# Differential attention: five score banks written by halves, one bank for the products, bias tiles loaded first

**Profiler page.** The page is one execution under the profiler, slowest core; times in us unless marked ns, Lnnn a source line. Parts: engine busy times, 40 slices in busy tenths (PEclk is TensorE's granted clock), DMA queues, the critical chain, the costliest instruction groups (busy, mean ns, idle before and its releaser), DMA issues. The chain is left out here.

```text
span 2512.7 us, 29091 instructions
## 1 busy us (share of the span) xinstructions
PE 2284.7 (91%) x11596; PEld 1867.8 (74%) x11596; DVE 1441.7 (57%) x2138; ACT 701.4 (28%) x862; POOL 746.1 (30%) x439
## 2 busy tenths in 40 slices
PE   5999987997889999999999989889965898999986
PEld 3887875676667888888888878778845686878875
DVE  4665435894648887677765663329881424731223
ACT  4104412675122222222222223224124322111121
POOL 0212220112517656655662221110000541221240
PEclk8999988999989999999999996899978998999998
DMA  6596421333113333333332111252236322111111
GB/s 244 209 304 183 125 93 52 109 111 134 43 42 97 111 104 105 116 113 113 113 119 73 51 42 67 76 160 83 96 98 197 146 114 70 51 42 51 42 51 67
DMA packets 108303, 264.98 MB, mean 105 GB/s; under 512 B 9415, under 2 KB 52839, under 8 KB 105065
## 3 DMA queue, kind: packets, MB, share of 16 engines
q1 hardware_dynamic: 105172, 258.04, 31.1%
q10 hardware_dynamic: 3000, 5.15, 0.6%
HBM read 222.79 MB, written 57.13 MB: 111 GB/s over the span
## 5 line engine op out<-in xcount | busy, mean ns | idle before, releaser
L2342 POOL TENSOR_TENSOR w_lo<-w_staged,w_hi 128x1024 fp32r<-128x1024 f32 x66 | 162.5, 2462 | 371.6 <-ACT w_hi L2437 371.5
L233 POOL TENSOR_TENSOR w_lo<-w_staged,w_hi 128x1024 fp32r<-128x1024 f32 (+1 forms) x34 | 83.2, 2449 | 254.8 <-ACT w_hi L200 254.7
L1263 PE MATMUL ps_in<-h_hi,w_hi 128*128 128x512 f32 x400 | 126.6, 398 | 9.4 <-DVE h_lo L648 9.1
L1255 POOL TENSOR_TENSOR w_lo<-w_staged,w_hi 128x1024 fp32r<-128x1024 f32 x23 | 58.1, 2527 | 229.1 <-ACT w_hi L1242 229.1
L366 POOL TENSOR_TENSOR w_lo<-w_staged,w_hi 128x1024 fp32r<-128x1024 f32 x24 | 58.0, 2418 | 228.4 <-ACT w_hi L349 228.4
L374 PE MATMUL ps_odd<-o_hi,w_hi 128*128 128x512 f32 x384 | 121.0, 397 | 4.2 <-DVE o_lo L648 4.2
L1263 PE MATMUL ps_in<-h_lo,w_hi 128*128 128x512 f32 x400 | 124.4, 392 | 0.0
L1263 PE MATMUL ps_in<-h_hi,w_lo 128*128 128x512 f32 x400 | 124.0, 391 | 0.0
L2437 ACT CAST w_hi<-w_staged 128x1024 fp32r<-128x1024 f32 x66 | 69.0, 1045 | 188.4 <-PE ps_dn L2378 188.4
L2248 DVE SCALAR_TENSOR_TENSOR ada_acc<-x_ctx,cond,ada_acc 128x512 f32<-128x512 f32 x112 | 119.8, 1100 | 2.0
L374 PE MATMUL ps_odd<-o_lo,w_hi 128*128 128x512 f32 x384 | 118.8, 391 | 0.0
(11 more groups left out here) (473 smaller groups left out, 5648.5 us busy)
## 6 DMA issues: line engine op xcount, KB each, us to landing
w_staged<-in_w_ff SPq DMA_DIRECT2D x66, 512.0 KB, 3.6
x_ctx<-in_w_ada SPq DMA_DIRECT2D x48, 512.0 KB, 5.1
x_in<-in_w_ada SPq DMA_DIRECT2D x16, 1024.0 KB, 8.0
scratch_bias<-scratch_line SPq DMA_DIRECT2D x32, 512.0 KB, 7.5
att_bias<-scratch_bias SPq DMA_DIRECT2D x32, 512.0 KB, 3.2
w_staged<-in_w_in SPq DMA_DIRECT2D x17, 512.0 KB, 4.6
ada_w<-in_w_ada SPq DMA_DIRECT2D x8, 1024.0 KB, 19.4
scratch_cp<-ff_shared SPq DMA_DIRECT2D x16, 384.0 KB, 5.8
```

The lines of the kernel that those rows point to most:

```text
L233: nc.gpsimd.tensor_tensor(st.lo[i % 2][:, 0:widths[i]], st.staged[i % 2][:, 0:widths[i]], st.hi[i % 2][:, 0:widths[i]].bitcast(F32), ALU.s ...
L1255: nc.gpsimd.tensor_tensor(st.lo[i % 2][:, :], st.staged[i % 2][:, :], st.hi[i % 2][:, :].bitcast(F32), ALU.subtract).then_inc(st.split, 1)
L1263: last = nc.tensor.matmul(ps[i % 2][:, a:a + BANK], u[i % 2][:, k * P:(k + 1) * P], r[:, k, a:a + BANK], start=(k == 0 and part == 0), sto ...
L2342: nc.gpsimd.tensor_tensor(st.lo[i % 2][:, :], st.staged[i % 2][:, :], st.hi[i % 2][:, :].bitcast(F32), ALU.subtract).then_inc(st.split, 1)
```

**Starting point.**

- time, median of 3 runs: 2517.22 us (2515.45 to 2518.7)
- profiled execution: 2514.42 us, span 2512.7 us
- TensorE busy: 2284.7 us (91%)
- VectorE, ScalarE, GpSimd busy: 1441.7, 701.4, 746.1 us
- attention stage in the span: about 427 to 608 us
- from 500 to 540 us: PE, DVE, ACT busy: 40.00, 36.25, 29.84 us; granted clock 1.00
- from 434 to 438 us, 440 to 442 us, 442 to 444 us: granted clock: 0.50, 1.00, 0.55

**Reference program.**

```python
def diff_attention(q, k, v, positions, rel_table, lam):
    # q, k: (B, H, 2, L, 64); v: (B, H, L, 128)
    ...
        s = jnp.einsum('bhiqd,bhikd->bhiqk', q_blk, k).astype(jnp.float32) * scale
        ...
        s = s + bias.transpose(0, 3, 1, 2)[:, :, None]
        p = jax.nn.softmax(s, axis=-1)
        a = p[:, :, 0] - lam * p[:, :, 1]
        return jnp.einsum('bhqk,bhkv->bhqv', a, v.astype(jnp.float32))
```

**Patch.** The scores get five banks instead of four. Map 0 always has banks 0 and 1; map 1 has banks 2 and 3 in even blocks, 3 and 4 in odd ones. TensorE computes the scores in two halves of two matmuls: the first half waits for the first bias add of the block before (map 0), the second half for the second. For map 1 the order of its two pieces is turned round in odd blocks, so that the first half writes the bank that the block before does not use. The two product tiles share one bank, so multiply(n) waits for take(n-1), and VectorE takes the product before the join. SyncE loads bias tiles 0 to 2 ahead of the first weight strip; the casts of the strips move to blocks 4 and 5 on ScalarE, their subtractions to blocks 8 and 9 on GpSimd.

```diff
--- before.py
+++ after.py
@@ -1859,9 +1859,10 @@
         o, junk = tile("att_o", [P, N, P]), tile("att_sq", [P, 2, P])
         top, low, total, inv = (tile(f"att_{n}", [P, N, 2]) for n in ("top", "low", "total", "inv"))
         ratio, ss, fac, g2 = (tile(f"att_{n}", [P, N]) for n in ("ratio", "ss", "fac", "g2"))
-        ps_s = ctx.enter_context(nc.psum_tensor("ps_s", [P, 2, L], F32))
+        ps_s = ctx.enter_context(nc.psum_tensor("ps_s", [P, 5, BANK], F32))
         ps_t = ctx.enter_context(nc.psum_tensor("ps_aT", [P, TT, P], F32))
-        ps_o = [ctx.enter_context(nc.psum_tensor(f"ps_o{s}", [P, BANK], F32)) for s in range(2)]
+        ps_out = ctx.enter_context(nc.psum_tensor("ps_o", [P, BANK], F32))
+        ps_o = [ps_out[:, s * P:(s + 1) * P] for s in range(2)]
         bias_loaded = [g.early(f"att_bias_loaded{s}") for s in range(2)]
         q_ready = g.early("att_q_ready")
         scored = g.early("att_scored")
@@ -1883,16 +1884,23 @@
         ident = g.consts[:, CONST["ident"]:CONST["ident"] + P]
         block = ctx.enter_context(nc.Block())
 
+        def score_bank(n, i, piece):
+            return piece + (2 + n % 2 if i else 0)
+
+        def score_map(n, i):
+            at = score_bank(n, i, 0)
+            return ps_s[:, at:at + 2, :].rearrange("p a n -> p (a n)")
+
         @block.sync
         def _(sp):
-            for i in range(2):
-                sp.dma_start(st.staged[i][:, :], g.dram["w_out"][i]).then_inc(st.loaded[i], 16)
             sp.wait_ge(image_stored, 16 * TT * HEADS)
             rows = g.dram["bias"].rearrange("h r k -> (h r) k")
             for n in range(N):
                 if n >= 2:
                     sp.wait_ge(biased, 2 * n - 2)
                 sp.dma_start(bias[n % 2][:, :], rows[n * P:(n + 1) * P, :]).then_inc(bias_loaded[n % 2], 16)
+                if 2 <= n < 4:
+                    sp.dma_start(st.staged[n - 2][:, :], g.dram["w_out"][n - 2]).then_inc(st.loaded[n - 2], 16)
 
         @block.gpsimd
         def _(pool):
@@ -1902,9 +1910,9 @@
                     pool.wait_ge(scored, n - 1)
                 nc.gpsimd.tensor_scalar(qs[n % 2][:, ::-1], mixed[:, HEADS + h, t * P:(t + 1) * P], DK ** -0.5, None,
                                         ALU.mult).then_inc(q_ready, 1)
-                if 4 <= n < 6:
-                    pool.wait_ge(st.hi_ready, base + n - 3)
-                    nc.gpsimd.tensor_tensor(st.lo[n - 4][:, :], st.staged[n - 4][:, :], st.hi[n - 4][:, :].bitcast(F32),
+                if 8 <= n < 10:
+                    pool.wait_ge(st.hi_ready, base + n - 7)
+                    nc.gpsimd.tensor_tensor(st.lo[n - 8][:, :], st.staged[n - 8][:, :], st.hi[n - 8][:, :].bitcast(F32),
                                             ALU.subtract).then_inc(st.split, 1)
 
         @block.tensor
@@ -1912,12 +1920,13 @@
             def scores(n):
                 h = n // TT
                 pe.wait_ge(q_ready, n + 1)
-                if n:
-                    pe.wait_ge(biased, 2 * n)
-                for at in range(0, L, BANK):
+                for half in range(2):
+                    if n:
+                        pe.wait_ge(biased, 2 * n - 1 + half)
                     for i in range(2):
-                        row = slice(DK * i, DK * i + DK)
-                        last = nc.tensor.matmul(ps_s[:, i, at:at + BANK], qs[n % 2][row, :], kd[row, h, at:at + BANK],
+                        row, piece = slice(DK * i, DK * i + DK), half ^ (i * n % 2)
+                        at = piece * BANK
+                        last = nc.tensor.matmul(ps_s[:, score_bank(n, i, piece), :], qs[n % 2][row, :], kd[row, h, at:at + BANK],
                                                 start=True, stop=True)
                 last.then_inc(scored, 1)
 
@@ -1932,10 +1941,10 @@
             def multiply(n):
                 h = n // TT
                 pe.wait_ge(copied, n + 1)
-                if n >= 2:
-                    pe.wait_ge(taken, n - 1)
+                if n:
+                    pe.wait_ge(taken, n)
                 for k in range(TT):
-                    last = nc.tensor.matmul(ps_o[n % 2][:, 0:P], aT[n % 2][:, k, :], vtok[:, k, HEADS + h, :], start=(k == 0), stop=(k == TT - 1))
+                    last = nc.tensor.matmul(ps_o[n % 2], aT[n % 2][:, k, :], vtok[:, k, HEADS + h, :], start=(k == 0), stop=(k == TT - 1))
                 last.then_inc(summed, 1)
 
             scores(0)
@@ -1952,7 +1961,7 @@
                 if h >= 2:
                     pe.wait_ge(placed, h - 1)
                 for t in range(TT):
-                    last = nc.tensor.transpose(ps_s[:, h % 2, t * P:(t + 1) * P], o[:, h * TT + t, :], ident)
+                    last = nc.tensor.transpose(ps_s[:, 2 * (h % 2) + t // 4, t % 4 * P:t % 4 * P + P], o[:, h * TT + t, :], ident)
                 last.then_inc(turned_back, 1)
 
         @block.scalar
@@ -1969,9 +1978,6 @@
                     act.wait_ge(squared, n - 1)
                 nc.scalar.activation(junk[:, n % 2, :], o[:, n, :], ACT.Square, accum_out=ss[:, n:n + 1]).then_inc(squared, 1)
 
-            for i in range(2):
-                act.wait_ge(st.loaded[i], loads[i] + 16)
-                nc.scalar.copy(st.hi[i][:, :], st.staged[i][:, :]).then_inc(st.hi_ready, 1)
             for n in range(N + 4):
                 if n < N:
                     act.wait_ge(lowered, n + 1)
@@ -1980,6 +1986,9 @@
                                              accum_out=total[:, n, i:i + 1]).then_inc(exped, 1)
                 if 1 <= n <= N:
                     take_turned(n - 1)
+                if 4 <= n < 6:
+                    act.wait_ge(st.loaded[n - 4], loads[n - 4] + 16)
+                    nc.scalar.copy(st.hi[n - 4][:, :], st.staged[n - 4][:, :]).then_inc(st.hi_ready, 1)
                 if n >= 4:
                     square(n - 4)
             act.wait_ge(factored, 3)
@@ -1987,7 +1996,7 @@
             for h in range(HEADS):
                 act.wait_ge(turned_back, h + 1)
                 nc.scalar.mul(mixed[:, HEADS + h, :].rearrange("p (t c) -> p t c", c=P)[:, :, ::-1],
-                              ps_s[:, h % 2, :].rearrange("p (t c) -> p t c", c=P),
+                              ps_s[:, 2 * (h % 2):2 * (h % 2) + 2, :].rearrange("p a (t c) -> p (a t) c", c=P),
                               g.vecs[:, VEC["diff_norm"]:VEC["diff_norm"] + 1]).then_inc(placed, 1)
 
         @block.vector
@@ -1998,7 +2007,7 @@
                 if n >= 2:
                     dve.wait_ge(joined, n - 1)
                 for i in range(2):
-                    nc.vector.tensor_tensor_reduce(e[n % 2][:, i, :], ps_s[:, i, :], bias[n % 2][:, :], 1.0, -3.0e38,
+                    nc.vector.tensor_tensor_reduce(e[n % 2][:, i, :], score_map(n, i), bias[n % 2][:, :], 1.0, -3.0e38,
                                                    ALU.add, ALU.max, top[:, n, i:i + 1]).then_inc(biased, 1)
                 dve.wait_ge(biased, 2 * n + 2)
                 nc.vector.tensor_scalar(low[:, n, :], top[:, n, :], -1.0, None, ALU.mult).then_inc(lowered, 1)
@@ -2016,15 +2025,15 @@
 
             def take(n):
                 dve.wait_ge(summed, n + 1)
-                nc.vector.tensor_copy(o[:, n, :], ps_o[n % 2][:, 0:P]).then_inc(taken, 1)
+                nc.vector.tensor_copy(o[:, n, :], ps_o[n % 2]).then_inc(taken, 1)
 
             for n in range(N + 3):
                 if n < N:
                     add_bias(n)
+                if n >= 3:
+                    take(n - 3)
                 if 1 <= n <= N:
                     join(n - 1)
-                if n >= 3:
-                    take(n - 3)
             dve.wait_ge(squared, N)
             nc.vector.tensor_tensor(g2[:, :], inv[:, :, 0], inv[:, :, 0], ALU.mult).then_inc(factored, 1)
             dve.wait_ge(factored, 1)
```

**Forecast.** The prediction took TensorE to bound the steady attention part at 4.78 us per block, with only the ramp shortened: 2.3 + 3.6 - 0.5 = 5.4 us off 2517.2 us gave 2511.8 us, range 2508.2 to 2516.0 us.

**Outcome.** About level: a run takes 0.35% less time than it did.

| | before | after |
|---|---|---|
| median of 9 runs | 2515.32 us (2512.62 to 2518.8) | 2506.73 us (2505.38 to 2511.69) |
| ratio | | 0.9965, 95% interval 0.9957 to 0.9973 |
| profiled execution, span | 2514.42 us, 2512.7 us | 2510.26 us, 2508.5 us |
| attention stage | 609.85 - 426.75 = 183.10 us | 604.30 - 428.29 = 176.01 us |
| ramp of the stage | 452.74 - 426.75 = 25.99 us | 447.06 - 428.29 = 18.77 us |

The kernel became faster by 0.35%, about 0.27% to 0.43% by the interval, or 6.8 to 10.8 us. The kernel before has a median of 2515.32 us here, over nine runs, where its first three had 2517.22 us. The nine runs of the new kernel lie in two groups with a gap between them, four from 2510.26 to 2511.69 us and then five from 2505.38 to 2506.73 us; the profiled execution, 2510.26 us, is of the first group, and no trace was taken in the second.

What follows compares the result with a forecast made beforehand.

Steps and rivals of the forecast that it cites:

- TensorE bounds the steady part, and its period stays: Steady part of attention: TensorE is the limit, so the period of 4.78 us per query block stays.
- The bias tile ahead of the weights: Ramp, first bias add: it waits for its tile until 433.42 us; loading bias before weights gives 2.3 us.
- Three steps of the ramp: Three score groups waiting for both adds of the block before; begun after the first add, each gains 1.2 us, 3.6 us.
- The clock may stay low longer: Ramp: TensorE's clock may stay low longer, so 0.5 us is taken off the gain.
- The feared other side: Waiting between halves breaks the 64-row matmul streams' overlap; one 0.43 us step in 31 blocks adds 13.3 us, giving 2525 us.

Runs made afterwards that it cites:

- the fill: Unread matmuls in TensorE's idle ramp time (512 columns behind scores 0, 512 + 256 behind scores 1), added to the changed kernel without its early start: 2512.77 us against 2517.03 us.

**Why the prediction was wrong: the clock gave time back instead of taking it.**

The main cause of the gain is that the start of the attention stage, its first four of 32 query blocks, called the ramp here, became 7.2 us shorter (25.99 to 18.77 us), while the rest of the stage changed by only 0.1 us. The largest part of these 7.2 us, 2.9 us, is TensorE's clock: two groups of score matmuls that ran at the low clock before run at full clock after. The earlier bias tile gave 2.3 us and the earlier start of the scores 2.0 us. The forecast was 5.4 us less, 2511.8 us, and the kernel took 2506.73 us, below the range of 2508.2 to 2516.0 us. The direction was right, the size was not. Scores 1 below are the matmuls that write the scores of block 1, and an add is VectorE's instruction that adds the bias to one of a block's two maps.

- TensorE bounds the steady part, and its period stays: right. From one block's scores to the next it is 4.78 us before and after, from scores 4 to scores 31 it is 128.86 and 128.85 us, and VectorE still waits 0.35 us per block for TensorE. Banks that come free earlier are worth nothing to an engine that is not waiting for them.
- The bias tile ahead of the weights gives 2.3 us: right. The first bias add came 6.09 us behind the start of the first scores before, 3.83 us after, 2.26 us less, and now waits for the scores.
- Three steps of the ramp gain one bias add each, 3.6 us: too large. With TensorE at full clock in both, the early start gave 2.03 us. The first step gave 1.14 us (from the first add to scores 1: 433.29 - 430.77 = 2.52 us without it, 434.08 - 432.70 = 1.38 us with it), the second 0.94 us (4.55 and 3.61 us between scores 1 and 2), the third 0.15 us (4.55 and 4.40 us between scores 2 and 3). In the third step VectorE is the limit: the add of block 2 follows straight behind VectorE's join of the two maps of block 0, 0.17 us after it, so earlier scores find VectorE busy. I had multiplied one add by three without asking who was next in line. From scores 3 to scores 4 it took 4.97 us against 4.77 us, since scores 3, with the wait for their second half in them, took 2.18 us instead of 1.99 us; so 0.2 us went back.
- The clock may stay low longer, for which 0.5 us of the gain was taken off: this is the step that failed, in sign and size. The clock gave 2.9 us. The prediction saw that two of the groups ran at half the clock, and took their length as given. In the kernel before, TensorE stood idle for 4.83 and 2.56 us ahead of scores 1 and 2, and these took 3.38 and 3.52 us, at a granted clock of 0.50 (434 to 438 us) and 0.55 (442 to 444 us); after the change the idle times are 1.43 us each, the granted clock is 1.00 from 434 us on, and they take 2.18 us, with a wait in them. That it is the clock, and not the transfers beside it, is shown by the kernel before with nothing changed but unread matmuls in that idle time: the clock was 1.00 from 434 us on, scores 1 and 2 took 1.99 us each, its ramp shrank by 2.91 us and the whole kernel took 2513.41 us against 2517.03 us. The Trainium skill, in "TensorE: Matmul & The Clock Gate", Part 1, lists two states of the clock gate: 1.2 GHz, the default and what idle time brings back, and 2.4 GHz once TensorE has been busy. The traces here agree, with 3.38 to 3.55 us for scores at a low granted clock and 1.99 us at 1.00.

The terms together: 2.3 + 3.6 - 0.5 = 5.4 us forecast, 2.3 + 2.0 + 2.9 = 7.2 us measured. In the traces both parts of the change were needed for the clock. With only the loads put back, scores 1 ran at the low clock (3.55 us) and the stage took 3.67 us longer; with only the early start taken away, scores 2 did (3.49 us) and it took 3.44 us longer. The whole kernel gained 8.6 us. The stage's 7.1 us alone would lie within the interval of 6.8 to 10.8 us, and no trace shows where the other 1.5 us would be.

That the median fell below the range is only in part the doing of these terms. Of the 5.1 us between forecast and result, 1.8 us are the terms (7.2 against 5.4 us), 1.9 us are the kernel before, which had 2517.22 us in three runs and 2515.32 us in nine, and 1.4 us are gain outside the ramp that no trace explains. With the terms sized right the forecast from 2517.2 us would have read 2510.0 us, inside the range, and the profiled execution took 2510.26 us. The clock term was wrong all the same: its sign was wrong.

The feared other side, that the wait between the halves would break the overlap of the two 64-row streams, did not happen: in the steady part eight score matmuls take 1.99 us with and without it. The read of one score bank beside the write of another cost nothing either: the add takes 1.22 to 1.23 us alone and beside TensorE. The Trainium skill, in "PSUM — Partial Sum Buffer", section "Summary: rules for kernel authors", advises a different bank where PSUM is read while a matmul runs; the fifth bank is what lets the first half of the next scores do so here.

**What to carry to other kernels.**

Where a stage starts with short bursts of TensorE between waits, price each burst at both clock levels: a wait taken away there can return its own length and also the difference of the levels on the burst behind it, here 2.9 us beside 4.3 us of waits. Count an early start only as far as the next engine is free, and expect nothing of it in a steady part where TensorE is already busy without a gap. To tell the clock from the waits, fill the idle time with unread matmuls in the unchanged kernel.

**What was not expected of the hardware.**

Nearly the same idle time did not bring the same clock. With the early start taken away TensorE was idle 2.57 us ahead of scores 1, which ran at full clock (1.99 us), and 2.56 us ahead of scores 2, which ran at the low one (3.49 us). So the length of the last idle time alone does not decide; what else does stays open. Nor did scores 0, 3.79 us each time, always bring the full clock. In the kernel before, the granted clock was 0.50 from 430 to 438 us, so it was not idle time that lowered it for scores 1: it had not risen. With only the loads put back it rose behind the same scores 0 (0.80 from 430 to 434 us) and fell when scores 1 had just begun (0.63 from 434 to 438 us). So the clock of a short burst depends on more than the burst and the idle time just ahead of it, and the 2.9 us are what it was worth in the traces taken. The clock at the end of the stage also varied: with the early start taken away, the 32 transposes there took 5.38 us without the fill and 6.42 us with it, in the same code, which moves the stage by 1 us. Each trace is one execution, so how often the ramp meets the low clock in the kernel before is known only through the timed runs, where the filled kernel gained 3.6 us in the median.
